# Stationary operands of a split-precision matmul stream: high and low parts interleaved in memory, buffers at other base addresses

## What was changed

Each stationary buffer keeps its size, but the axis of the two parts becomes the innermost: element t of the high part and element t of the low part are neighbours, so that a weight load, and the writes of ScalarE and VectorE into a part, go in steps of 8 bytes where they went in steps of 4. `parts` gives the old order of indices as a view, so the code that uses the buffers is untouched. The filler ahead of the buffers also changes: xT still begins at remainder 0 by 512, g_oT at 128, hT at 256, xT_q and d_oT at 384.

```diff
+        def parts(buffer):
+
+            return buffer[:, :, :, :].rearrange("p k t c -> p c k t")
+
         place("gap_x", 0)
         x = sb("x", [P, TB, D])
-        xT = sb("xT", [P, 2, KT, S], F32R)
+        xT = parts(sb("xT", [P, KT, S, 2], F32R))
...
-            place("gap_g", 0, s1)
-            g_oT = sb("g_oT", [P, 2, KT, S], F32R, s1)
+            place("gap_g", 128, s1)
+            g_oT = parts(sb("g_oT", [P, KT, S, 2], F32R, s1))
...
-            place("gap_h", 0, s1)
-            hT = sb("hT", [P, 2, FKT, S], F32R, s1)
+            place("gap_h", 256, s1)
+            hT = parts(sb("hT", [P, FKT, S, 2], F32R, s1))
...
-            place("gap_d", 0, s1)
+            place("gap_d", 384, s1)
             with ExitStack() as s2:
-                xT_q = sb("xT_q", [P, 2, KT, S], F32R, s2)
-            d_oT = sb("d_oT", [P, 2, KT, S], F32R, s1)
+                xT_q = parts(sb("xT_q", [P, KT, S, 2], F32R, s2))
+            d_oT = parts(sb("d_oT", [P, KT, S, 2], F32R, s1))
```

## The program it belongs to

```python
def swiglu(h, w_in, w_out):
    g, u = jnp.split(h @ w_in, 2, axis=-1)
    return (jax.nn.silu(g) * u) @ w_out
...
# layer 0: gated linear attention (w_in: 2048 x 6160, w_out: 2048 x 2048), then SwiGLU
x = x + gla_mixer(rms_norm(x, gla_attn_norm[i]), gla_w_in[i], ..., gla_w_out[i])
x = x + swiglu(rms_norm(x, ffn_norm[l]), ffn_w_in[l], ffn_w_out[l])   # 2048 x 11264, 5632 x 2048
# layer 1: shared keys and values (w_kv: 2048 x 4096), differential attention, then SwiGLU
k_shared, v_shared = shared_kv(x, kv_norm, w_kv, k_norm)
x = x + diff_attention(rms_norm(x, diff_attn_norm[j]), k_shared, v_shared, diff_w_q[j], ..., diff_w_out[j], lambda_init)
x = x + swiglu(rms_norm(x, ffn_norm[l]), ffn_w_in[l], ffn_w_out[l])
```

## Where the time went without the edit

| what | value |
|---|---|
| median of three runs | 2245.89 us |
| profiled execution, its time | 2246.32 us |
| profiled execution, its span | 2244.5 us |
| TensorE matmul (PE) busy | 2233.9 us, 100% of the span, 10042 instructions |
| TensorE weight load (PEld) busy | 1846.0 us, 82% |
| VectorE (DVE) busy | 1181.2 us, 53% |
| ScalarE (ACT) busy | 1047.6 us, 47% |
| chain of work that ended last | PE 99% of the span; lines 471, 472, 473 have 32% each |
| granted TensorE clock | 1.0 of full speed throughout |
| read from device memory | 414.82 MB, 186 GB/s over the span |

### One profiled run, no edit

One profiled execution on the slowest core, in us unless ns is written; L12 is line 12 of the kernel. 1 busy time (PEld: TensorE's weight loads), 2 busy tenths in 40 slices (PEclk: granted clock), 3 DMA queues, 4 the chain that ended last, 5 costly groups with the idle time before them and its releaser, 6 DMA issues.

```text
span 2244.5 us, 27137 instructions
## 1 busy us (share of the span) xinstructions
PE 2233.9 (100%) x10042; PEld 1846.0 (82%) x10042; DVE 1181.2 (53%) x1288; ACT 1047.6 (47%) x1403; POOL 34.9 (2%) x62
## 2 busy tenths in 40 slices
PE   8999999999999999999999999999999999999999
PEld 7888778888888888888888888888888888888887
DVE  4555455555555555444455565555555555554443
ACT  5555444444444444444456565554444444444333
POOL 1000000000000000000001000000000000000000
PEclk9999999999999999999999999999999999999999
DMA  7555555667676676665655555566767776666665
GB/s 246 174 165 162 167 168 188 187 197 214 194 210 205 203 208 201 205 192 189 193 181 177 165 173 160 168 181 191 209 192 214 204 213 199 204 208 196 195 193 165
DMA packets 233311, 429.60 MB, mean 191 GB/s; under 512 B 18616, under 2 KB 30096, under 8 KB 233232
## 3 DMA queue, kind: packets, MB, share of 16 engines
q1 hardware_dynamic: 232576, 426.95, 62.7%
q0 software_dynamic: 384, 1.05, 0.2%
q10 hardware_dynamic: 272, 0.52, 0.1%
HBM read 414.82 MB, written 2.10 MB: 186 GB/s over the span
## 4 chain that ended last, share of the span: by engine, by line
PE 99%; DMA 0%; SPq 0%; DVE 0%; DVEq 0%; issue 0%
PE acc L471 32%; PE acc L473 32%; PE acc L472 32%; PE tps L482 2%; PE side L545 0%; PE side L694 0%; DMA x<-in_x 0%; PE side L532 0%; PE side L520 0%; PE side L556 0%; PE side L692 0%; PE side L716 0%; PE side L715 0%; PE side L717 0%; PE side L576 0%; PE side L575 0%
## 5 line engine op out<-in xcount | busy, mean ns | idle before, releaser
L1096 DVE TENSOR_TENSOR w_lo<-raw,w_hi 128x1024 fp32r<-128x1024 f32 x784 | 957.1, 1224 | 942.2 <-ACT w_hi L775 938.8
L775 ACT ACTIVATE w_hi<-raw 128x1024 fp32r<-128x1024 f32 x784 | 827.6, 1059 | 1065.9 <-PE acc L473 1064.1
L471 PE MATMUL acc<-w_hi,xT 128*128 128x512 f32 x2048 | 805.8, 393 | 0.1
L473 PE MATMUL acc<-w_hi,xT 128*128 128x512 f32 x2048 | 798.4, 390 | 0.0
L472 PE MATMUL acc<-w_lo,xT 128*128 128x512 f32 x2048 | 797.6, 389 | 0.0
L471 PEld LDWEIGHTS acc<-w_hi,xT 128*128 128x128 f32 x2048 | 385.1, 188 | 81.8 <-issue 2.7
L473 PEld LDWEIGHTS acc<-w_hi,xT 128*128 128x128 f32 x2048 | 384.9, 188 | 81.0
L472 PEld LDWEIGHTS acc<-w_lo,xT 128*128 128x128 f32 x2048 | 385.2, 188 | 79.9 <-issue 0.7
L471 PE MATMUL acc<-w_hi,hT 128*128 128x512 f32 x704 | 274.1, 389 | 0.0
L473 PE MATMUL acc<-w_hi,hT 128*128 128x512 f32 x704 | 273.9, 389 | 0.0
L472 PE MATMUL acc<-w_lo,hT 128*128 128x512 f32 x704 | 273.9, 389 | 0.0
(11 more groups left out here) (147 smaller groups left out, 1059.0 us busy)
## 6 DMA issues: line engine op xcount, KB each, us to landing
raw<-in_ffn_w_in SPq DMA_DIRECT2D x352, 512.0 KB, 4.0
raw<-in_ffn_w_out SPq DMA_DIRECT2D x176, 512.0 KB, 4.7
raw<-in_gla_w_in SPq DMA_DIRECT2D x96, 512.0 KB, 3.8
raw<-in_w_kv SPq DMA_DIRECT2D x64, 512.0 KB, 3.7
raw<-in_gla_w_out SPq DMA_DIRECT2D x32, 512.0 KB, 4.3
raw<-in_diff_w_q SPq DMA_DIRECT2D x32, 512.0 KB, 4.3
raw<-in_diff_w_out SPq DMA_DIRECT2D x32, 512.0 KB, 3.7
tok<-scratch SPq DMA_DIRECT2D x352, 32.0 KB, 3.2
```

Source lines behind the costliest of these rows:

```text
L471: nc.tensor.matmul(acc[p][tb][:, :], hi, w_hi[:, slot, j, :], start=(kt + j == 0), stop=False)
L473: last = nc.tensor.matmul(acc[p][tb][:, :], lo, w_hi[:, slot, j, :], start=False, stop=(kt + j == n_kt - 1))
L775: nc.scalar.activation(w_hi[:, slot, :, :], raw[:, slot, :, :], ACT.Copy).then_inc(hi_done, 1)
L1096: nc.vector.tensor_tensor(w_lo[:, slot, :, :], raw[:, slot, :, :], w_hi[:, slot, :, :].bitcast(F32), ALU.subtract).then_inc(lo_done, 1)
```

## A guess before measuring

TensorE was taken as the bound: 9408 split matmuls at 227 ns make about 2133 of the 2246 us. With that distance unchanged and at most 1 us for early writes, it predicted 2247 us, range 2200 to 2375 us.

## On the chip

The edit cost 2.7% of the run time.

The changed kernel takes 2306.57 us (median of four runs, 2305.95 to 2307.66) against 2245.68 us for the kernel before on the same chip: 60.9 us more, a ratio of 1.0272 with a 95% interval of 1.0254 to 1.0289. The profiled execution's span is 2304.2 us, and its rows show a granted TensorE clock of 1.0, as before.

A forecast was written before the change was run, and what follows sets the result against it.

The forecast's parts named there:

- likeliest case: Weight loads of the split matmuls: slow by less than the free 39 ns, distance stays 227 ns; within 0.2%, chance 0.47.
- the slower case: Whole kernel: slower by over 0.2%, chance 0.33; the strongest way there gave about 2370 us.
- What bounds the kernel: TensorE, on 99% of the chain that ended last: 9408 split matmuls at 227 ns, about 2133 of 2246 us.
- The slack: Weight loads beside matmuls: 188 ns of 227, so 39 ns free; a load about a fifth longer stays hidden.
- The way to the slower side: Split matmuls: load reads take turns with the moving operand's, twice the bytes twice the turns; 240 ns, about 2370 us.
- the 13 ns beyond the bare 213 ns: Each split matmul: time above 512 moving columns at 2.4 GHz, about 126 us in all.
- The writes: ScalarE (467 ns) and VectorE (476 ns) into the buffers: may lengthen, only the first few count, 1 us at most.
- The remainders: Stationary buffers' start addresses: another address pattern could give back up to 126 us, about 2120 us, partly in some buffers.

## Afterwards

### Why the prediction was right in its range and wrong in its likeliest case

The forecast was 2247 us, with a range of 2200 to 2375 us, a chance of 0.47 that nothing would change and 0.33 for slower. The kernel took 2306.57 us. The range held this only because it reached out to the price of the slower case.

The main cause is the step of 8 bytes in the weight loads. With every buffer put back to remainder 0 and only the interleaving kept, the kernel took 2308.75 us against 2245.61 us; with the remainders alone it took 2251.88 us; and with the same step but other neighbours (the two token tiles in place of the high and low parts) 2308.64 us. With xT as the stationary operand, 512 columns took 233.3 ns from start to start where they had taken 227.0 ns.

**What bounds the kernel.** Said: TensorE, by the distance of 227 ns between 9408 split matmuls. Right. The longer distances in the trace add up to 57.8 us and a small product that reads xT as its moving operand to 3.5 us, 61.3 us in all, against 60.9 us measured.

**The slack.** Said: a load takes 188 ns beside a matmul, 39 ns of the distance are free, so a load that lengthens by less stays hidden and the time stays at 2247 us. This is the step that failed. The load did lengthen by only 5 ns, to 193 ns, well within the slack, and the distance rose by 6.4 ns all the same. The free time of the loads was no measure of what they cost: with a step of 16 bytes a load took 310 ns, longer than the distance of 235 ns, and in the profile's records the loads overlapped. With the buffers at other remainders and a step of 4 bytes the load stayed at 188 ns, and the distance still rose from 227.3 to 232.5 ns in three of them. What a load costs is the time that it adds to the matmul beside it. Two runs point to where the two meet, in the reads of the two operands. With the interleaved stationary buffers, all at remainder 0, left as they were and only the moving weights shifted by 128 bytes, the kernel went from 2308.75 to 2291.87 us, the matmuls from 233.3 to 231.4 ns, and the loads from 193 to 196 ns. And with plain float32 products, where the moving operand goes through at half the rate, loads with a step of 8 bytes cost nothing: 429 ns a pass, as with a step of 4. The first few split matmuls of the other kernels say the same: they start 427 ns apart, with a step of 4 bytes and with one of 8. What meets there, and by which rule, is argued from these times and not seen in a trace.

The Trainium skill says the contrary, in "TensorE: Matmul & The Clock Gate", section "Step-by-step: what each phase is for": loads and the moving operand have two independent read ports, and "Loading the next tile's weights doesn't steal SBUF read bandwidth from the running matmul." The distance of 233.3 ns in place of 227.0 beside a load with a step of 8 bytes disagrees, and so does the run with the shifted moving weights, 2308.75 against 2291.87 us. The measurement decides.

**The way to the slower side.** Said: if the 13 ns beyond the bare 213 ns are turns that the load's reads take, twice the bytes cost twice the turns: 240 ns, about 2370 us. The runs fit that kind of mechanism, but not its size. The distance rose by 6.4 ns and not by 13, and a second doubling of the span, to a step of 16 bytes, added only 1.7 ns more (2332.48 us). So the loss is not in proportion to the bytes spanned. At 16 bytes the loads had no idle time left, so there they may set the distance by themselves; no run separates that. The first 13 ns were gone where the moving operand went at half the rate: 427 and 429 ns against twice 213.3 ns. That suggests that they are of the same kind. At the full rate no run took them away, so it stays open.

**The writes.** Said: 467 ns on ScalarE and 476 ns on VectorE may lengthen, off the path, 1 us at most. Right: 482 and 477 ns, and the first split matmul started at 10.08 us where it had started at 10.04. At a step of 16 bytes the writes of hT on ScalarE went to 1144 ns, where they had taken 624 ns at a step of 4. The Trainium skill, in "SBUF — State Buffer", section "Door 1: The DMA port swizzle (why `[64,N]` ≈ `[32,N]`)", says that accesses are at full rate while at least two fall into a line of 16 bytes. By that rule float32 in steps of 8 bytes, two to a line, would still be free. These writes and the loads nearly agree (624 to 658 and 188 to 193 ns at 8 bytes, 1144 and 310 ns at 16). The matmul's distance and the moving operand do not: they paid at 8 bytes, 227.0 to 233.3 ns and, for 256 columns, 117 to 227 ns.

**What was not seen.** xT is also the moving operand of one small product. Read in steps of 8 bytes, its 32 matmuls took 7.45 us where they had taken 3.92 us.

**The remainders.** Said: another address may give time back, in some buffers alone. Right for this layout, and half the story: remainders of 128 and 384 gave 1.8 ns a matmul back with a step of 8 bytes, and cost 5.3 ns with a step of 4. A remainder of 256 was as good as 0 in both.

What stays open is the rule by which the two reads meet. The runs show that the step counts, that the address of either operand counts, and that the loss is not in proportion to the bytes spanned. They do not show how many reads of which kind collide, and that only the addresses relative to each other matter is not shown: no run shifted both operands by the same amount.

### What to carry to other kernels

In this kernel a weight load that was hidden in time was not free. While the moving operand goes through at full rate, keep the stationary operand contiguous, and read the cost from the distance between matmul starts and not from the load's own duration or its idle time. Where both operands are read at full rate, their start addresses are worth a trial: 128 bytes were worth 0.7% in one layout, and cost 5.3 ns per matmul in another. Before a buffer gets a new layout, list every use of it: the one moving operand that came to be read in steps of 8 bytes took nearly twice as long.

### What the runs showed of the hardware that was not expected

- In the profile's records weight loads overlap each other: at a step of 16 bytes each took 310 ns and one started every 235 ns.
- At half the rate of the moving operand the step of the load made no difference: 429 ns a pass in float32, and 427 ns in the first split matmuls, at 4 and at 8 bytes.
- The address of the moving operand alone changed both its own time (233.3 to 231.4 ns) and that of the load beside it (193 to 196 ns).
- The same remainders of 128 and 384 bytes in the stationary buffers were bad at a step of 4 bytes (227.3 to 232.5 ns) and good at a step of 8 (233.2 to 231.5 ns).
- A step of 8 bytes nearly doubled the time of a moving operand (3.92 to 7.45 us for 32 matmuls of 256 columns), and 16 bytes added little: 231 ns from start to start, against 227 ns at 8 and 117 ns at 4.
